# Values of the third dilated group by seven block products, with the weight sums on GpSimd

**Profiler page.** The page is one execution under the profiler, slowest core; times in us unless marked ns, Lnnn a source line. Parts: engine busy times, 40 slices in busy tenths (PEclk is TensorE's granted clock), DMA queues, the critical chain, the costliest instruction groups (busy, mean ns, idle before and its releaser), DMA issues.

```text
span 2057.9 us, 20122 instructions
## 1 busy us (share of the span) xinstructions
PE 1555.9 (76%) x8210; PEld 813.3 (40%) x8210; DVE 457.1 (22%) x998; ACT 284.8 (14%) x630; POOL 60.0 (3%) x73
## 2 busy tenths in 40 slices
PE   7999999999998999999998646445455455464454
PEld 3865564444434777888454212111121112111111
DVE  5515432522214224242245001000010001000001
ACT  6213140300002221212133000000000000000000
POOL 0000100000001000201000000000000000000000
PEclk9999999999999999999999867677677677776778
DMA  9579536799988623345338999999999999999996
GB/s 380 197 287 380 224 105 242 278 391 428 428 351 309 245 82 103 131 170 185 130 140 351 382 428 428 428 429 428 427 427 427 429 427 428 428 428 428 427 428 261
DMA packets 91726, 670.15 MB, mean 326 GB/s; under 512 B 7952, under 2 KB 14888, under 8 KB 49648
## 3 DMA queue, kind: packets, MB, share of 16 engines
q1 hardware_dynamic: 87920, 655.60, 77.8%
q0 software_dynamic: 3568, 13.13, 1.9%
q10 hardware_dynamic: 144, 0.09, 0.0%
HBM read 663.52 MB, written 5.27 MB: 325 GB/s over the span
## 4 chain that ended last, share of the span: by engine, by line
PE 60%; DMA 34%; DVE 3%; ACT 1%; SPq 1%; issue 1%; DVEq 0%; ACTq 0%
PE psum L1176 12%; PE psum L1888 11%; PE psum L1187 10%; DMA work<-in_w_down 7%; DMA ring<-in_w_up 7%; PE psum L1540 5%; DMA ring<-in_w_gate 5%; DMA work<-in_w_gate 4%; DMA ring<-in_w_down 3%; DMA work<-in_w_up 3%; PE psum L1593 3%; PE psum L1453 2%; PE psum L1769 2%; PE psum L1518 2%; PE psum L1232 2%; DMA extra<-in_w_down 1%
## 5 line engine op out<-in xcount | busy, mean ns | idle before, releaser
L1888 PE MATMUL psum<-work,prob 128*32 128x512 f32 x944 | 237.0, 732 | 141.1 <-DMA ring<-in_w_up 62.4
L1888 PE MATMUL psum<-ring,prob 128*32 128x512 f32 x896 | 225.4, 723 | 131.1 <-DMA work<-in_w_up 51.6
L1176 PE MATMUL psum<-hT,ring 128*128 128x256 f32 x1152 | 272.7, 383 | 4.8 <-DVE hT L185 2.1
L1176 PEld LDWEIGHTS psum<-hT,ring 128*128 128x128 f32 x1152 | 212.2, 192 | 39.1 <-issue 6.4
L1187 PE MATMUL psum<-ring,hT 128*128 128x512 f32 x448 | 204.7, 603 | 1.0 <-ACT hT L185 1.0
L1888 PEld LDWEIGHTS psum<-work,prob 128*32 128x32 f32 x944 | 57.5, 131 | 239.4 <-issue 239.2
L1888 PE MATMUL psum<-ring,hT 128*32 128x512 f32 x448 | 101.3, 740 | 64.4 <-DMA extra<-in_w_down 23.1
L1888 PE MATMUL psum<-work,hT 128*32 128x512 f32 x448 | 101.7, 745 | 58.1 <-DMA ring<-in_w_down 37.3
L1888 PEld LDWEIGHTS psum<-ring,prob 128*32 128x32 f32 x896 | 54.5, 130 | 220.2 <-issue 220.1
L1888 PE MATMUL psum<-extra,prob 128*32 128x512 f32 x208 | 118.0, 731 | 24.9 <-DMA work<-in_w_gate 14.5
L185 DVE TENSOR_TENSOR mod<-psum,mod 128x512 f32<-128x512 f32 x16 | 11.1, 692 | 553.6 <-PE psum L1888 553.6
(11 more groups left out here) (394 smaller groups left out, 1703.4 us busy)
## 6 DMA issues: line engine op xcount, KB each, us to landing
work<-in_w_up SPq DMA_DIRECT2D x37, 2048.0 KB, 24.6
ring<-in_w_gate SPq DMA_DIRECT2D x36, 2048.0 KB, 20.3
ring<-in_w_up SPq DMA_DIRECT2D x36, 2048.0 KB, 24.6
work<-in_w_gate SPq DMA_DIRECT2D x34, 2048.0 KB, 22.4
ring<-in_w_down SPq DMA_DIRECT2D x34, 2048.0 KB, 24.8
work<-in_w_down SPq DMA_DIRECT2D x31, 2048.0 KB, 24.7
ring<-in_unit_weights SPq DMA_DIRECT2D x48, 1024.0 KB, 8.3
ring<-in_w_in SPq DMA_DIRECT2D x46, 1024.0 KB, 6.9
```

Of the source, the lines that this page charges most:

```text
L1176: mm = pe.matmul(o[:, wide(j * S, S)], w[:, ch], actT[:, c, :], start=(c == 0), stop=(c == KC - 1))
L1888: mm = pe.matmul(o[wide(i * CAP2, CAP2), :], lhs(chunks_per * piece + c, i), R.slot(l + i, (chunks_per, width))[:, c, wide(b * BANK, BANK) ...
```

**Starting point.**

- time, median of 3: 2058.48 us (2058.18 to 2059.52)
- the profiled execution: 2059.65 us, span 2057.9 us
- busy in the span: TensorE 1555.9, VectorE 457.1, ScalarE 284.8, GpSimd 60.0 us
- values of group 1: from 893.14, first score 919.38 us
- values of group 2: from 984.91, first score 1013.32 us
- DMA: 670.15 MB, mean 326 GB/s

**Task.**

```
c_q, c_kv, k_pe, dil, gates = split(h @ w_in)
for gi, (window, d) in enumerate(((128, 1), (512, 4), (2048, 16))):
    q, k, v = dil[:, :, gi, 0], dil[:, :, gi, 1], dil[:, :, gi, 2]     # v = h @ (a 1024 x 1024 slice of w_in)
    o_g, lse_g = dilated_band_attention(q, k, v, ...)
o_b = sum_g softmax(lse)_g * o_g
x = x + gt1 * ((g_a * o_a + g_b * o_b) @ w_out)
x = x + gt2 * expert_choice_ffn(...)                                  # 16 experts, 1024 x 2048 x 3 weights each
```

**Change tried.** Group 2 uses the seven products too (`SEVEN_GROUPS` 3), chunks m = 4 and 5. Their weight sums are made on GpSimd, within its loop over the bias tiles: those of chunk 4 after the bias sum of tile 17, those of chunk 5 after that of tile 18. VectorE makes those of chunks 0 to 3 as before. The first load into `extra` waits for the last product of group 2, and comes behind the loads of the gate weights in the queue.

```diff
-        SEVEN_GROUPS, HALF = 2, BANK // 2
+        SEVEN_GROUPS, DVE_SIDES, HALF = 3, 4, BANK // 2
...
+            def weight_sides(m):
+
+                g, i = divmod(m, 2)
+                b11, b12, b21, b22 = (weights_block(g, i, k, n) for k in range(2) for n in range(2))
+                for n, _, _, _ in chunk_loads[f"dil_v{g}_{i}"]:
+                    pool.wait_ge(*arrived(n))
+                pool.wait_ge(*done(seven_job(m - 1, "S3.T3")))
+                for k, (to, one, other) in enumerate(((side3, b22, b12), (b12, b12, b11), (side2, b22, b12), (side4, b21, side2))):
+                    if k:
+                        pool.wait_ge(seven_sides, 4 * m + k)
+                    if k == 3:
+                        pool.wait_ge(*done(seven_job(m - 1, "A22.T4")))
+                    nc.gpsimd.tensor_tensor(to, one, other, ALU.subtract).then_inc(seven_sides, 1)
...
                 if n:
                     mask_bias(n - 1)
+                if n == LAST * DIL_HEADS + 2:
+                    weight_sides(4)
+                if n == LAST * DIL_HEADS + 3:
+                    weight_sides(5)
             mask_bias(BIAS_LOADS - 1)
...
-                if i == 0:
+                if i == 0 and m < DVE_SIDES:
                     weight_sides(m + 1, False)
                 product_taken("S4.B22", values_block(g, i, 0, 1), first_16)
                 product_taken("A22.T4", values_block(g, i, 1, 0), first_167)
-                if i == 0:
+                if i == 0 and m < DVE_SIDES:
                     weight_sides(m + 1, True)
```

**Estimate beforehand.** The prediction took TensorE to bound the kernel where the change acts: 3.4 us saved by fewer products, less a 2.1 us wait for GpSimd's sums, wins 1.3 us, giving 2057.2 us, range 2055.6 to 2058.9.

**After the run.** The kernel needs nearly the same time, 0.12% more.

The kernel took 2060.10 us with the change (2058.31 to 2063.15, 20 runs) and 2058.02 us before it in the same comparison (20 runs). The ratio is 1.0012 with a 95% interval of 1.0007 to 1.0018: slower by 2.1 us at the medians and 2.5 us by the ratio, 1.4 to 3.7 us by its interval. The profiled execution took 2060.18 us with a span of 2058.4 us.

What follows compares the result with a forecast made beforehand.

Steps and rivals of the forecast that it cites:

- 14 products save 3.4 us of TensorE: Group 2's value stage on TensorE: 14 block products replace 64 matmuls, so without waits the first score comes 3.4 us earlier.
- The first chunk's sums are ready in time: GpSimd's four weight sums for group 2's first chunk start behind the bias sum at 974.3, end near 984, cost nothing.
- TensorE waits about 2.1 us for the second chunk's sums: GpSimd's second-chunk sums start at 993.5, three end near 1000.8; TensorE, done at 998.7, waits about 2.1 us.
- its way to the other side: GpSimd's sums slow to some 4 us beside VectorE, second chunk waits 7 us: 2062.1 us; slower by over 0.2%: 0.06.
- Behind the wait the products go on at 1.73 us: Group 2's products on TensorE: each priced at 1.73 us, with no extra term for products after the wait.
- So 1.3 us are won: Whole change: 3.4 us saved on TensorE less 2.1 us of waiting for GpSimd's sums makes it 1.3 us faster.
- The late expert load costs nothing: Load into the ninth place goes out some 90 us later; DMA engines are 0.39 busy after 1013, so it fits.
- VectorE's merge ends by 995 and its takings catch up: VectorE's merge of groups 0 and 1 ends by 995, and its output sums catch up behind it.
- The stream of expert weights moves with TensorE: From 1160 DMA is full at 428 GB/s; the stream starts when TensorE frees its places, so moves 1.3 us earlier.

**Why the prediction was wrong.**

The prediction said 2057.2 us, 1.3 us faster. The kernel became 2.1 us slower, 2060.10 us, a ratio of 1.0012 (1.0007 to 1.0018). That is a loss within the 0.2% in which it saw the time likely to stay, but the other way round than forecast and outside its range of 2055.6 to 2058.9.

The main cause: TensorE waits 3.3 us in the middle of the third group's products for the weight sums of the second chunk, which GpSimd makes at 2.35 us each or more, and comes out of the wait at half its clock, which costs another 1.66 us on the next product. Together 4.98 us stand against the 3.46 us that fewer products save. With these sums made earlier into a free place, the same 14 products took 24.95 us up to the first score instead of 29.93, and the kernel ran at 0.9986 of the time before (0.9977 to 0.9995).

Two steps of the prediction failed: the wait was mis-sized by 1.2 us, and the half clock behind it, 1.66 us, stood at nothing. Either miss alone would have left the stage about where it was (3.46 - 3.32 = 0.14 us won, or 3.46 - 2.1 - 1.66 = -0.3 us); both together made it slower. Step by step:

- *14 products save 3.4 us of TensorE.* Right. With no wait the stage, from the first product to the first score, went from 28.41 to 24.95 us. (The prediction's 64 matmuls and eight to a product are recorded instructions, two for each matmul; its sum holds all the same.)
- *The first chunk's sums are ready in time.* Right: they ended at 983.07, TensorE began the products at 984.09.
- *TensorE waits about 2.1 us for the second chunk's sums.* The wait was seen, but this term of the sum was too small: TensorE lost 3.32 us there. The first sum began 0.33 us behind the end of the product that it waits for, where 0.1 us had been allowed, and took 3.13 us and not 2.34. It began at 993.07, while VectorE was in the last operation of its merge, until 993.99. The prediction had this only as its way to the other side, with 4 us for every sum; one sum was hit, by 0.8 us. This is what the Trainium skill states in "SBUF — State Buffer", section "SBUF: two separate sides": a VectorE operation with two SBUF inputs and a GpSimd operation that reads SBUF share a pair of ports, and the one that starts first holds it for its whole instruction. The traces agree: a 128x256 sum of VectorE took 2.46 us beside GpSimd instead of 0.42, while operations with an input in PSUM kept 0.42. One operation did not get its turn by order of start; it is told in the last section.
- *Behind the wait the products go on at 1.73 us.* This step failed: the sum had no term for it. The product behind the wait took 3.39 us, at a granted clock of 0.53, and that of the whole stage fell from 1.00 to 0.94. With the wait filled by seven useless matmuls, and everything else equal, that product took 1.83 us, the clock stayed 1.00 and the kernel ran in the time of before (ratio 1.0000, 0.9992 to 1.0009). The Trainium skill, "TensorE: Matmul & The Clock Gate", section "What's actually happening", has 1.2 GHz as the state of an idle array and 2.4 GHz as that of a busy one; the two durations of the same product, 3.39 and 1.73 us, agree. The kernel before already had such a place, and the prediction made no use of it. Its timeline of TensorE in the expert stage reads:

```profile
1151.24 0.59 PE L1888 MATMUL psum<-extra,prob 128*32 128x512 f32 x1
...
1156.89 0.59 PE L1888 MATMUL psum<-extra,prob 128*32 128x512 f32 x1 [3.95 <-DMA work<-in_w_gate]
...
1157.95 1.06 PE L1888 MATMUL psum<-extra,prob 128*32 128x512 f32 x1
...
1158.80 1.06 PE L1888 MATMUL psum<-extra,prob 128*32 128x512 f32 x1
```

  About 1 us after the end of an idle time of 3.95 us the same matmul took 1.06 us where it had taken 0.59. There the slower matmuls began a little behind the idle time and not, as after the change, right behind it; the granted clock was 0.50 from 1159.00 to 1160.50.
- *So 1.3 us are won.* The sum had 3.4 - 2.1. With the measured terms it is 3.46 - 3.32 - 1.66 = -1.52 us, and with that sign it lies inside the interval of the loss, 1.4 to 3.7 us.
- *The late expert load costs nothing.* Right as far as the runs resolve it: that delay alone, put into the kernel before, gave a ratio of 1.0001 (0.9992 to 1.0010).
- *VectorE's merge ends by 995 and its takings catch up.* Right, it ended at 993.99, and no product waited for a bank. But the prediction gave no reason for it, and so was right in part by luck: it held only because the wait for the fifth product kept GpSimd out of the merge's way. With the second chunk's sums moved to a free place but kept at the same place in GpSimd's order, they ran beside the merge, TensorE waited 4.19 us for VectorE, and the kernel took 2061.08 us, a ratio of 1.0023.
- *The stream of expert weights moves with TensorE.* Compatible with the traces: from the first product to the issue of the load into `work` at the head of that stream pass 1163.24 - 984.09 = 179.15 us after and 1162.66 - 984.91 = 177.75 before, 1.40 more, against 1.52 in the stage.

**What to carry to other kernels.**

A saving on the bounding engine of 3 us is undone by one wait of 3 us, and the wait costs more than its length when the engine comes back at half its clock; price both, and look in the trace for a place where the same kind of idle time ended. Work for another engine should be placed by when its operands and its destination are free: here a destination that the products themselves held set the start, and two free places and one step earlier in GpSimd's order turned a ratio of 1.0012 into 0.9986. Work on GpSimd beside a chain of VectorE operations on SBUF is not free for that chain, and a short operation can wait there as long as a large one: one of 0.18 us took 2.73.

**What the runs showed of the hardware.**

The first two points are from the kernel in which the sums of the second chunk have a place of their own but the same place in GpSimd's order.

- A VectorE operation of 128x16 took 2.73 us, and 0.18 us in the kernel before. It is recorded from 984.60, while a GpSimd sum ran until 984.99, but it ended only behind the following GpSimd sum as well, at 987.33. That GpSimd sum, recorded from 984.93, had gone ahead of VectorE's waiting operation.
- It was not always so. In the same trace VectorE's operation was the next one:

```profile
996.41 2.34 POOL L1046 TENSOR_TENSOR extra<-ring,work 128x1024 f32<-128x1024 f32 x1 [4.22 <-PE psum L1794]
998.71 2.24 POOL L1025 TENSOR_TENSOR work<-work 128x512 f32<-128x512 f32 x1
...
996.45 3.38 DVE L185 TENSOR_TENSOR work<-work,table 128x1024 f32<-128x1024 f32 x1
```

  It waited behind the GpSimd sum that ended at 998.75, and ended at 999.83, while GpSimd's next sum took 2.24 us instead of 1.28 and ended at 1000.95. What decides who comes next stays open.
- The loss from the clock was nearly the same behind the shorter and the longer of two waits: 3.39 us for the product behind a wait of 3.16 us, and 1007.42 - 1003.91 = 3.51 us behind one of 4.19 us. In both only this one product was slow.
